# Moving weight splits, one down unit and half of the pooling matmuls at the stage ends of a fourteen-stage kernel

## The edit

Five places of the order change; no operation is added or taken away. In an FFN stage the first step does one split fewer ahead of the gate's activation and product, and the splits left out follow behind. In a conv stage the first down unit, which stood in the second of four blocks, stands in the last block, ahead of its third projection; the order of the weight loads follows, and the three other down units are split ahead of that block's last product. In the pooling stage TensorE does four of its windows' matmuls when the first block of tokens is there, and waits for the second block in two steps. At the end of the attention and mix stages VectorE does the split of the next stage's third unit behind the low part of the transposed rows of h = 0, not ahead of it.

```diff
@@ -38,7 +38,11 @@
 LO_RING = 6
 HI_RING = 4
 H_BUFFERS = 3
-CONV_FIRST = (0, 3, 7, 10)
+CONV_FIRST = (0, 3, 6, 9)
+CONV_LAST = (2, 5, 8, 12)
+CONV_DOWN = 11
+CONV_BEFORE = (3, 6, 9, 13)
+CONV_WITHIN = (5, 8, 11, 16)
 FFN_STEPS = FF // W
 LAMBDA_INIT = 0.8 - 0.6 * float(np.exp(-0.3 * 2))
 BIG = 2.0 ** 99
@@ -476,12 +480,12 @@
                     w_in, w_out = chunks(a["conv_w_in"][ia]), a["conv_w_out"][ia]
                     for i in range(D // W):
                         for part in (1, 2, 0):
+                            if part == 0 and i == D // W - 1:
+                                load(u, chunks(w_out[0:W, :]))
+                                u += 1
                             c0 = part * D + i * W
                             if u:
                                 load(u, w_in[:, :, c0:c0 + W])
-                            u += 1
-                        if i == 1:
-                            load(u, chunks(w_out[0:W, :]))
                             u += 1
                     for i in range(1, D // W):
                         load(u + i - 1, chunks(w_out[i * W:(i + 1) * W, :]))
@@ -700,11 +704,12 @@
                 product_columns(4)
                 for i in range(1, D // W):
                     pe.wait_ge(u_ready, seen.next(u_ready))
-                    for n in range(3):
-                        feature_unit(u + CONV_FIRST[i] + n, 4 + n if n < 2 else 6 + i % 2)
-                    if i == 1:
+                    for n in range(2):
+                        feature_unit(u + CONV_FIRST[i] + n, 4 + n)
+                    if i == D // W - 1:
                         pe.wait_ge(h_ready, seen.next(h_ready))
-                        out_unit(u + 6, h_hi[0], h_lo[0], True)
+                        out_unit(u + CONV_DOWN, h_hi[0], h_lo[0], True)
+                    feature_unit(u + CONV_LAST[i], 6 + i % 2)
                 seen.skip(u_ready, 1)
                 xs = [(h_hi[i % H_BUFFERS], h_lo[i % H_BUFFERS]) for i in range(1, D // W)]
                 for n in range(3):
@@ -716,15 +721,27 @@
             def pool(u):
 
                 pe.wait_ge(mixer_loaded, 16 * 2)
-                pe.wait_ge(xn_ready, seen.next(xn_ready, 4))
                 near = P - 8
+
+                def window(g, c, h):
+
+                    f = slice((2 * g + c) * P, (2 * g + c + 1) * P)
+                    if h == 0:
+                        return pe.matmul(pair(4 + g)[:, c, :], Y[:, 0, f], windows[:, 0, g, :],
+                                         start=True, stop=False)
+                    return pe.matmul(pair(4 + g)[:, c, near:], Y[:, 1, f], windows[:, 1, g, near:],
+                                     start=False, stop=True)
+
                 for g in range(4):
-                    for c in range(2):
-                        f = slice((2 * g + c) * P, (2 * g + c + 1) * P)
-                        pe.matmul(pair(4 + g)[:, c, :], Y[:, 0, f], windows[:, 0, g, :], start=True, stop=False)
-                        mm = pe.matmul(pair(4 + g)[:, c, near:], Y[:, 1, f], windows[:, 1, g, near:],
-                                       start=False, stop=True)
-                    mm.then_inc(xnT_done, 1)
+                    if g % 2 == 0:
+                        pe.wait_ge(xn_ready, seen.next(xn_ready))
+                    window(g, 0, 0)
+                for g in range(4):
+                    if g % 2 == 0:
+                        pe.wait_ge(xn_ready, seen.next(xn_ready))
+                    window(g, 0, 1)
+                    window(g, 1, 0)
+                    window(g, 1, 1).then_inc(xnT_done, 1)
                 hi, lo = unit_there(u, KC)
                 for h in range(H):
                     rows = slice(h * P, (h + 1) * P)
@@ -1087,7 +1104,8 @@
                 b_prod = seen.now(prod_ready)
                 for i in range(FFN_STEPS):
                     second = block_units(u, i)[1]
-                    advance(min(second + 5, end + 2))
+                    early = 1 if i == 0 else 0
+                    advance(min(second + 5 - early, end + 2))
                     for h in range(H):
                         if i == 0:
                             act.wait_ge(rstd_ready, seen.next(rstd_ready))
@@ -1099,7 +1117,7 @@
                             result_of(second)
                         act.activation(gate[:, h, :], bank(4 + 2 * (i % 2) + h)[:, 0:W], ACT.Silu,
                                        scale=rstd[:, 2 + h:3 + h]).then_inc(gate_ready, 1)
-                    advance(min(second + 6, end + 2))
+                    advance(min(second + 6 - early, end + 2))
                     act.wait_ge(prodT_done, seen.next(prodT_done))
                     copy(h_hi[i % H_BUFFERS][:], pair(4 + 2 * (i % 2))).then_inc(hh_ready, 1)
                     advance(min(second + 7, end + 2))
@@ -1110,10 +1128,10 @@
                 seen.skip(pads_ready, 1)
                 for i in range(D // W):
                     first = u + CONV_FIRST[i]
-                    advance(first + 3)
+                    advance(u + CONV_BEFORE[i])
                     result_of(first)
                     copy(gate[:], pair(4)).then_inc(gate_ready, 1)
-                    advance(first + 5)
+                    advance(u + CONV_WITHIN[i])
                     if i == 0:
                         act.wait_ge(prodT_done, seen.next(prodT_done))
                         copy(u_pad[:, :, 1:1 + S], pair(4)).then_inc(u_ready, 1)
@@ -1476,18 +1495,18 @@
                 dve.wait_ge(pads_ready, seen.next(pads_ready))
                 for i in range(D // W):
                     first = u + CONV_FIRST[i]
-                    advance(first + 3)
+                    advance(u + CONV_BEFORE[i])
                     dve.wait_ge(gate_ready, seen.next(gate_ready))
                     result_of(first + 1)
                     if i == 0:
                         dve.tensor_tensor(prod[:], gate[:], pair(5), ALU.mult).then_inc(prod_ready, 1)
-                        advance(first + 5)
+                        advance(u + CONV_WITHIN[i])
                     else:
                         dve.tensor_tensor(u_pad[:, :, 1:1 + S], gate[:], pair(5), ALU.mult).then_inc(u_ready, 1)
                     dve.wait_ge(u_ready, seen.next(u_ready))
                     link(depthwise(conv_a, conv_b, u_pad, taps, 3, 2 * i))
-                    advance(first + 5)
-                    result_of(first + 2)
+                    advance(u + CONV_WITHIN[i])
+                    result_of(u + CONV_LAST[i])
                     dve.tensor_tensor(h_full[:], conv_a[:], pair(6 + i % 2), ALU.mult).then_inc(full_ready, 1)
                     low_of_h(i, h_full[:])
 
@@ -1842,10 +1861,12 @@
                     else:
                         seen.skip(ss_ready, 2)
                         normed_rows(h)
-                    if h == 0:
+                    if h == 0 and st["kind"] not in ("attn", "mix"):
                         advance(end + 3)
                     if new["kind"] != "pool":
                         transposed(h)
+                    if h == 0:
+                        advance(end + 3)
                 if new is not None:
                     advance(end + 4)
                 if later:
```

## What the kernel has to compute

```python
def first_block(x, ...):                 # stages: conv, ffn, pool, ffn, attn, ffn, conv, ffn
    for i in range(4):
        hn = _rms(x, g[0])
        if i % 3 == 0:   m = _conv_mixer(hn, ...)   # three projections, 3-tap conv, product, w_out
        elif i % 3 == 1: m = _pool_mixer(hn, ...)   # window means of 2, 4, 8, 16 tokens minus x, 4 group matrices
        else:            m = _diff_attention(hn, ...)
        x = x + _rms(m, g[1])
        f = (silu(xn @ w_gate) * (xn @ w_up)) @ w_down      # xn = _rms(x, g[2]), width 2816
        x = x + _rms(f, g[3])

def second_block(x, ...):                # twice: ffn, mix, ffn
    for layer in range(2):
        x = x + 0.5 * rms_norm(swiglu(rms_norm(x, g[0]), ...), g[1])
        x = x + rms_norm(token_mixer(rms_norm(x, g[2]), ...), g[3])   # dilated attention beside an mLSTM
        x = x + 0.5 * rms_norm(swiglu(rms_norm(x, g[4]), ...), g[5])
```

## Where the time went without the edit

| | before |
|---|---|
| median of three runs, us | 2233.67 (2228.42 to 2236.56) |
| profiled execution, us | 2231.22 |
| its span, us | 2229.2 |
| PE busy, us | 2161.7 (97%) |
| VectorE busy, us | 1282.5 (58%) |
| ScalarE busy, us | 1021.2 (46%) |
| DMA, mean rate | 176 GB/s |
| weight splits on VectorE (L1392), 349 times | 797.5 us busy, 2290 ns each |
| weight splits on ScalarE (L1048), 349 times | 664.7 us busy, 1911 ns each |
| down matmuls of 512 columns (L516, w_hi by h_hi), 768 times | 306.8 us busy, 399 ns each |

### One profiled run, no edit

One profiled execution on the slowest core, in us unless ns is written; L12 is line 12 of the kernel. 1 busy time (PEld: TensorE's weight loads), 2 busy tenths in 40 slices (PEclk: granted clock), 3 DMA queues, 4 the chain that ended last, 5 costly groups with the idle time before them and its releaser, 6 DMA issues.

```text
span 2229.2 us, 26907 instructions
## 1 busy us (share of the span) xinstructions
PE 2161.7 (97%) x11220; PEld 1820.5 (82%) x11220; DVE 1282.5 (58%) x1400; ACT 1021.2 (46%) x1166; POOL 106.2 (5%) x234
## 2 busy tenths in 40 slices
PE   7999989999999999999999999999999999999998
PEld 7878867888978889888878888878888888877887
DVE  5655555455565555755565457775556455877543
ACT  4454444444454444454444444654445444555442
POOL 0010011000010000000020000010001000001000
PEclk9999989999999999999999999999999999999999
DMA  8475546555445556465565554236557555424552
GB/s 258 152 258 186 189 151 191 180 187 191 146 150 190 189 169 198 163 208 189 187 224 189 189 163 140 95 127 199 186 168 252 182 186 173 130 91 153 185 185 94
DMA packets 291512, 392.46 MB, mean 176 GB/s; under 512 B 10356, under 2 KB 257956, under 8 KB 291264
## 3 DMA queue, kind: packets, MB, share of 16 engines
q1 hardware_dynamic: 283744, 368.22, 51.0%
q10 hardware_dynamic: 4032, 14.68, 2.1%
q0 software_dynamic: 3616, 7.85, 1.2%
HBM read 389.65 MB, written 2.11 MB: 176 GB/s over the span
## 4 chain that ended last, share of the span: by engine, by line
PE 87%; DVE 6%; ACT 3%; DMA 2%; issue 1%; POOL 1%; ACTq 0%; SPq 0%; POOLq 0%; DVEq 0%
PE psum L516 27%; PE psum L518 26%; PE psum L517 26%; DVE w_lo L1392 3%; PE psum L574 2%; ACT w_hi L1048 1%; ACT squares L1074 1%; PE psum L603 1%; DMA raw<-in_ffn_w_in 1%; PE psum L937 1%; PE psum L965 1%; DVE X L1834 0%; POOL rstd L1875 0%; DMA raw<-in_ffn_w_up 0%; DMA raw<-in_conv_w_in 0%
## 5 line engine op out<-in xcount | busy, mean ns | idle before, releaser
L1392 DVE TENSOR_TENSOR w_lo<-raw,w_hi 128x2048 fp32r<-128x2048 f32 x349 | 797.5, 2290 | 467.4 <-ACT w_hi L1048 467.0
L1048 ACT ACTIVATE w_hi<-raw 128x2048 fp32r<-128x2048 f32 x349 | 664.7, 1911 | 274.3 <-PE psum L518 187.9
L516 PE MATMUL psum<-w_hi,xT 128*128 128x512 f32 (+1 forms) x1840 | 698.0, 379 | 21.3 <-DVE xT L1427 10.8
L517 PE MATMUL psum<-w_lo,xT 128*128 128x512 f32 (+1 forms) x1840 | 685.0, 372 | 0.0
L518 PE MATMUL psum<-w_hi,xT 128*128 128x512 f32 (+1 forms) x1840 | 684.7, 372 | 0.0
L516 PEld LDWEIGHTS psum<-w_hi,xT 128*128 128x128 f32 x1840 | 348.6, 189 | 88.9 <-issue 19.2
L518 PEld LDWEIGHTS psum<-w_hi,xT 128*128 128x128 f32 x1840 | 348.6, 189 | 62.0
L517 PEld LDWEIGHTS psum<-w_lo,xT 128*128 128x128 f32 x1840 | 349.4, 190 | 57.6
L516 PE MATMUL psum<-w_hi,h_hi 128*128 128x512 f32 x768 | 306.8, 399 | 8.1 <-DVE h_lo L1434 4.4
L518 PE MATMUL psum<-w_hi,h_lo 128*128 128x512 f32 x768 | 303.7, 395 | 0.0
L517 PE MATMUL psum<-w_lo,h_hi 128*128 128x512 f32 x768 | 303.5, 395 | 0.0
(11 more groups left out here) (214 smaller groups left out, 1380.5 us busy)
## 6 DMA issues: line engine op xcount, KB each, us to landing
raw<-in_ffn_w_in SPq DMA_DIRECT2D x176, 512.0 KB, 4.8
raw<-in_ffn_w_gate SPq DMA_DIRECT2D x88, 512.0 KB, 4.0
raw<-in_ffn_w_up SPq DMA_DIRECT2D x88, 512.0 KB, 5.0
raw<-in_ffn_w_down SPq DMA_DIRECT2D x44, 1024.0 KB, 4.9
raw<-in_ffn_w_out SPq DMA_DIRECT2D x44, 1024.0 KB, 4.9
raw<-in_mix_w_in SPq DMA_DIRECT2D x28, 1024.0 KB, 5.3
raw<-in_conv_w_in SPq DMA_DIRECT2D x24, 1024.0 KB, 5.2
raw<-in_attn_w_qkv SPq DMA_DIRECT2D x12, 1024.0 KB, 5.3
```

The costliest lines, as they stand in the source:

```text
L516: pe.matmul(dst, l_hi, r_hi, start=first, stop=False, skip_group_check=loose)
L517: pe.matmul(dst, l_hi, r_lo, start=False, stop=False, skip_group_check=loose)
L1048: return act.activation(dst, source, ACT.Copy, **kw)
L1392: dve.tensor_tensor(w_lo[u % LO_RING][:], raw[u % LO_RING][:], f32(w_hi[hi_slot[u]][:]), ALU.subtract).then_inc(lo_ready, 1)
```

## Measured

Run time stayed within half a per cent, down by 0.27%.

The kernel takes 2225.93 us (median of ten runs, 2222.25 to 2229.32) against 2233.08 us before, a ratio of 0.9973 with a 95% interval of 0.9965 to 0.9980: 7.1 us faster, half of the 14 us that were forecast. The profiled execution after took 2224.14 us, its span 2222.1 us. PE busy is the same, 2161.2 us after and 2161.7 us before; what changed is how long it stands still, 60.9 us of its span against 67.5 us. The mean granted clock of the two profiled executions is the same, 0.990.

A forecast was written before the change was run, and what follows sets the result against it. TensorE, busy 97% of the span, was taken to bound the kernel. Terms of 7.2, 4.5, 2.5 and 3 us, together 17 us, less 3 us for delayed second-block rows, gave 2233.7 - 14 = 2219.5 us, range 2209 to 2231 us.

The forecast's parts named there:

- The term for the FFN heads: FFN heads: TensorE waits 3.2 us for the first product; one split less ahead of it wins nearly all, 3 us.
- The term for the ends of attention and mix: Ends of attention and two mix stages: low parts no longer wait behind a 2.2 us split, 1.5 us each, 4.5 us.
- The conv term: Ends of both conv stages: split waits of 3.6 us and slow matmuls of 1.8 us at each end go, 7.2 us.
- The pooling term: Pooling stage: second block's rows needed 0.7 us sooner, four of sixteen matmuls (0.6 us each) out of the way, about 2.5 us.

## Review

### Why the prediction was wrong

**The direction was right, the sum was twice the truth.** Forecast were 14 us, measured were 7.1 us. The main cause of the shortfall: the heads of the FFN stages 1 and 3 (behind the first conv stage and behind pooling) are held by weights that land late, because GpSimd's transfers of constants share the DMA engines with them. Time won in these heads turned into waiting, and in stage 3 into a stretch at the low clock behind it. Time won ahead of them was kept, since the transfers moved with it: the late down unit of stage 3 was issued at 348.8 us before and at 341.6 us after, and took 14.6 and 14.4 us. With these transfers held back until the middle of each FFN the changed kernel took 2215.0 us, 18.1 us under the kernel before; the kernel before with the same hold won only 5.2 us. So the change is worth 18.1 - 5.2 = 12.9 us where the weights are in time, and 5.8 us of that were lost to the late ones; by the intervals of the times this is good to some 4 us. The profiles agree: how much earlier the same instruction of TensorE (PE) starts after the change, called the lead here, falls by 1.3 us in the head of stage 1 and by 2.8 us in that of stage 3, and falls in neither when the transfers are held back in both kernels. The Trainium skill's page "DMA: Bandwidth & Descriptors" says under "Issuing engines are not separate DMA queues" that transfers started by different engines run on the same 16 DMA engines and interleave. The trace agrees with that rule: in 16 us at the head of stage 3 GpSimd's queue had 54.6% of the engines' time for 1.43 MB, SyncE's 45.8% for 2.61 MB, and a down unit that lands in 6.3 us without them took 14.4 us.

**The term for the FFN heads failed.** The prediction took the 3.2 us that PE waited there for the gated products, found one split less ahead of the first, and counted 3 us as won, without asking what would hold PE next. The wait for the first product did go. But in stage 3 the second product stands behind the split of the late down unit in either order. The kernel before met the late weights earlier: PE stood for 2.93 us ahead of the first down unit, and ran that unit at a low clock (0.58 of full from 361 to 368 us), while the product behind it, which waits for the late unit, was made at 367.6 us and could not have come sooner. With less ahead of it PE reached the second product earlier, stood for 5.38 us in one piece, and had the low clock behind the product, where it counts: the lead fell from 8.2 to 5.5 us. With the heads alone put back the kernel took 2227.6 us against 2225.9 us; with the transfers held back in both, 2218.9 us against 2215.0 us. So the order of the heads is worth 3.9 us by these medians where the weights are in time, about as forecast, and 1.7 us, within the noise, where they are late. That the 2.93 us stood in the list of waits of the kernel before, under the low part of the product, was passed over.

**The term for the ends of attention and mix failed.** It moved a weight split behind the low part of the first block's rows, and was sized at 1.5 us at each of three ends, less 3 us for later rows of the second block. The size leaned on the longest wait of its kind, 1.9 us, but that one stands at the start of the kernel; at the three ends PE waited 1.02 us each. These waits went, and three of 1.43 us for the rows came: with the old order there the kernel took 2222.3 us, not more than 2225.9 us, and its trace gains some 0.6 us at each of the ends. The rest of the 3.6 us is not shown to come from them. The split of 2.2 us had filled the time in which VectorE waits for ScalarE's copy of the transposed rows. Moved behind, it left VectorE idle first (0.78 and 1.13 us at the end of attention) and then delayed everything on the second block. So 4.5 us were counted as won and 3 us as lost, where the traces have 3 x 1.02 = 3.1 us won and 3 x 1.43 = 4.3 us lost.

**The conv term held, a little large.** Forecast were 7.2 us: two stops of 1.8 us for a split of a down unit and a slow clock of 1.8 us behind each. With the conv stages in their old order the kernel took 2231.4 us, 5.5 us more. Both stops came back with their 1.8 us, but the clock fell behind only one of them. What was mis-sized is the clock: its loss of about 1.7 us comes with some stops and not with others of the same length. Over the whole of the profiled executions it gave nothing back: the mean granted clock is 0.990 before and after.

**The pooling term held, a little small.** Forecast were 2.5 us, for rows that come 0.7 us sooner and four of sixteen matmuls out of the way. The traces give 3.8 us between the end of the FFN ahead of it and its last transposes. The rows did come 0.7 us sooner: PE's wait for them ended 4.1 us earlier than before, and 3.4 us of that is the lead with which the stage began. The matmuls behind the stop took 5.1 us instead of 8.2 us. The forecast's own parts, 0.7 us and four times 0.6 us, add up to 3.1 us and not to 2.5 us, and its 0.6 us is half of a row that holds the two records of one matmul; that PE's wait fell by just 6.8 - 4.3 = 2.5 us is chance, since the wait is only one part of the gain. Pooling was not run alone.

**Not settled:** summed by the leads, the two conv stages won 8.0 us, pooling 3.8 us and the FFN stages 0.5 us in all, and attention and the two mix stages lost 5.1 us, most of it not at their ends: the lead of the profiled executions falls by 3.8 us in the last mix. The granted clock tells where, in one window of the kernel after and then one of the kernel with the change but the old conv stages (busy time of PE, its weight loads, VectorE, ScalarE and GpSimd, then granted clock, DMA share, GB/s):

```profile
1866.00:1870.00 4.00, 3.30 (x16) 3.04 (x15) 2.63 (x3) 2.52 (x3) 0.00 (x0) 0.50 0.49 160
```

```profile
1864.00:1870.00 6.00, 5.49 (x31) 4.27 (x30) 5.41 (x6) 3.64 (x7) 0.61 (x2) 1.00 0.98 327
```

No part of the change acts in that stretch, and other kernels of this study fell to the low clock there too, the kernel before with the transfers held back among them. The kernel with the old order at the ends of attention and mix runs the same program in this stage up to its end, and there its execution loses 3.0 us less than the change's. So it is mostly the spread between executions and not the change; what makes the clock fall in one and not in another stays open. The same spread limits the leads above: up to the end of attention that kernel and the changed one are the same program, and the two profiled executions are 5.0 us apart there, 3.3 us of it by longer stops for late weights and a slow clock in the heads of the FFN stages 1 and 3.

### What to carry to other kernels

A list of waits is not a sum of gains: ask of each wait what would hold the engine next, and if that is a transfer, look at what else is on the DMA engines in that stretch before counting the wait as won. A long operation standing ahead of a short one may be filling a wait of its own engine; moving it behind helps only if the engine has nothing to wait for there. Bulk transfers that are needed late belong in the middle of a long stage, not at its head, where in this kernel the next units of weights are awaited: here that was worth 11 us with the change, more than the whole change, and 5.2 us without it. It is not free: a new wait of 0.9 us came in the middle of stage 1, where some of them now run.

### What was not expected

About a third of the bytes took more than half of the DMA engines' time: 1.43 of 4.1 MB, GpSimd's constants, held them for 54.6% of 16 us, and the rate fell from 380 to as little as 20 GB/s.

The clock fell behind some stops of 1.8 us and not behind others: 0.57 of full in one conv end and 1.00 in the other, with the same stop of 1.81 us. The granted clock has two levels here, 1.2 and 2.4 GHz. The Trainium skill's page "TensorE: Matmul & The Clock Gate" gives under "Wait — 56ns, not 53.3ns?" 426.7 ns from start to start for 512 columns at the low level and 215.7 ns at the high one. This case's trace agrees with the first, 0.43 us, and shows a little more than the second, 0.23 us.
